# Zero products on TensorE in three waits between the second norm, the routing and the first gather

### What does this kernel compute?

```python
hx2 = rms_norm(x_new, norm2_g) * (1.0 + sc2) + sh2
x_new = x_new + gt2 * hier_moe(hx2, w_group, w_router, w_gate, w_up, w_down)

def hier_moe(h, w_group, w_router, w_gate, w_up, w_down):
    g_prob = softmax(ht @ w_group); g_sel = argmax(g_prob)          # one group of four
    e_prob = softmax((ht @ w_router) of that group)                 # eight experts in it
    top_p, top_i = lax.top_k(e_prob, 2)
    ...
    y = (silu(xb @ w_gate[e]) * (xb @ w_up[e])) @ w_down[e]         # 1024 -> 768 -> 1024
    ...                                                             # weighted sum over a token's two experts
```

### Which lines change?

A helper issues n matmuls of the zeros tile (128x512, bf16) with itself into bank 7. It is called with 14 behind `sum_n2`, behind `h2_turn3` and behind `bias_turn`, each time ahead of the semaphore wait of the job that follows. The wait for the zeros tile stands at the start of TensorE's program as well.

```diff
+            def keep_busy(n):
+
+                for _ in range(n):
+                    pe.matmul(bank[7][:, :], lhsT=zeros[:, 0:P], rhs=zeros[:, :], start=True, stop=True, skip_group_check=True)
+
...
+            pe.wait_ge(sem("zeros_ready"), 1)
             pe.wait_ge(sem("consts_loaded"), 16)
...
             sum_job("sum_n2", "n2", squares)
+            keep_busy(14)
             pe.wait_ge(sem("router_loaded"), 32)
             b = open_job("logits")
...
                 turn_job(f"h2_turn{i}", [hT[:, 4 * (i % 2) + c, (i // 2) * P:(i // 2 + 1) * P] for c in range(4)])
+            keep_busy(14)
             b = open_job("positions")
             pe.wait_ge(sem("assigned"), 2)
...
+            keep_busy(14)
             pe.wait_ge(sem("job_emptied"), done_jobs[0])
             pe.wait_ge(sem("zeros_ready"), 1)
             for i in range(4):
```

### What did one profiled run look like?

How to read it: one execution, slowest core, us unless ns; L and a number is a source line. 1 busy time by engine, 2 the same in 40 slices (tenths; PEclk the granted TensorE clock), 3 DMA queues, 4 the chain that set the end, 5 groups by cost and what they waited for, 6 DMA issues and landing times.

```text
span 1680.4 us, 23285 instructions
## 1 busy us (share of the span) xinstructions
PE 1579.1 (94%) x10042; PEld 1139.1 (68%) x10046; DVE 563.1 (34%) x980; ACT 329.6 (20%) x529; POOL 23.0 (1%) x31
## 2 busy tenths in 40 slices
PE   6997679999999999999999989999979999899996
PEld 4775565555555555555555559999867867799996
DVE  4748540111111110111011155556336264365553
ACT  2103110111111111111111132222110031244441
POOL 0011000000000000000000000000110000000000
PEclk9997878999999999999999979999989999999997
DMA  9960565999999999999999666777297500445540
GB/s 372 359 223 1 200 272 213 429 428 432 432 430 433 432 431 434 431 430 431 433 432 432 240 248 251 272 280 284 73 339 283 202 1 1 150 141 196 171 168 25
DMA packets 124507, 480.35 MB, mean 286 GB/s; under 512 B 6317, under 2 KB 53674, under 8 KB 108082
## 3 DMA queue, kind: packets, MB, share of 16 engines
q1 hardware_dynamic: 120896, 476.99, 71.0%
q10 hardware_dynamic: 3121, 1.18, 0.3%
q0 software_dynamic: 448, 1.59, 0.3%
HBM read 478.68 MB, written 1.06 MB: 286 GB/s over the span
## 4 chain that ended last, share of the span: by engine, by line
PE 90%; DVE 5%; ACT 2%; DMA 1%; ACTq 1%; issue 1%; SPq 0%; DVEq 0%
PE psum L1107 20%; PE psum L861 16%; PE psum L1173 16%; PE psum L1122 10%; PE psum L1194 8%; PE psum L1081 7%; PE psum L1092 4%; PE psum L877 2%; DMA arena<-in_w_in_dram 1%; PE psum L960 1%; PE psum L1115 1%; PE psum L886 1%; PE psum L1001 1%; PE psum L1012 1%; PE psum L895 1%
## 5 line engine op out<-in xcount | busy, mean ns | idle before, releaser
L1107 PE MATMUL psum<-arena,mixT 128*64 128x384 f32 x2048 | 338.5, 489 | 0.8 <-ACT mixT L727 0.8
L1107 PEld LDWEIGHTS psum<-arena,mixT 128*64 128x64 f32 x2048 | 147.9, 138 | 192.4 <-issue 192.4
L861 PE MATMUL psum<-hT,arena 128*128 128x256 f32 (+1 forms) x784 | 174.5, 384 | 10.4 <-DMA arena<-in_w_in_dram 8.9
L1686 DVE TENSOR_TENSOR mixT<-mixT,psum 128x384 f32<-128x384 f32 x32 | 26.5, 827 | 470.5 <-ACT mixT L732 470.5
L861 PEld LDWEIGHTS psum<-hT,arena 128*128 128x128 f32 (+1 forms) x784 | 150.0, 192 | 33.1 <-DMA arena<-in_w_in_dram 9.3
L1122 PE MATMUL psum<-arena,small 128*64 128x512 f32 x768 | 171.9, 596 | 0.0
L1081 PE MATMUL psum<-mixT,h_rows 128*128 128x64 f32 x1056 | 124.9, 278 | 0.0
L1081 PEld LDWEIGHTS psum<-mixT,h_rows 128*128 128x128 f32 x1056 | 123.8, 196 | 0.7 <-DVE mixT L1675 0.7
L1122 PEld LDWEIGHTS psum<-arena,small 128*64 128x64 f32 x768 | 52.3, 137 | 96.8 <-issue 96.8
L1173 PE MATMUL psum<-ff_x_hi,ff_w_hi 128*128 128x256 f32 x704 | 107.0, 294 | 8.8 <-ACT ff_x_hi L671 8.8
L1728 DVE TENSOR_TENSOR ff_w_lo<-arena,ff_w_hi 128x2048 fp32r<-128x2048 f32 x44 | 100.8, 2290 | 16.8 <-ACT ff_w_hi L761 15.3
(11 more groups left out here) (265 smaller groups left out, 1441.8 us busy)
## 6 DMA issues: line engine op xcount, KB each, us to landing
arena<-in_w_gate_dram SPq DMA_DIRECT2D x32, 3072.0 KB, 13.4
arena<-in_w_up_dram SPq DMA_DIRECT2D x32, 3072.0 KB, 20.2
arena<-in_w_down_dram SPq DMA_DIRECT2D x32, 3072.0 KB, 16.6
arena<-in_ffn_w_in_dram SPq DMA_DIRECT2D x44, 1024.0 KB, 7.2
arena<-in_w_ada_dram SPq DMA_DIRECT2D x18, 2048.0 KB, 11.7
arena<-in_w_mod_dram SPq DMA_DIRECT2D x12, 2048.0 KB, 16.2
arena<-in_w_in_dram SPq DMA_DIRECT2D x11, 2048.0 KB, 13.5
arena<-in_ffn_w_out_dram SPq DMA_DIRECT2D x22, 1024.0 KB, 4.8
```

What stands on the lines that cost most here:

```text
L861: last = pe.matmul(dst, lhsT=lhs[i], rhs=rhs[i], start=(i == 0), stop=(i == n - 1))
L1107: last = pe.matmul(b[64 * half:64 * half + 64, 0:HALF_E], lhsT=xeT[:, k, :], rhs=w[:, k, half * HALF_E:(half + 1) * HALF_E], start=(k == 0 ...
L1686: nc.vector.tensor_tensor(hidden.rearrange("q (c p) -> q p c", c=3), gate_act.rearrange("q (p c) -> q p c", c=3), bank[5][:, 0:HALF_E].rea ...
```

### How fast was the old version?

| | before |
|---|---|
| median of three runs | 1677.26 us (1676.73 to 1679.07) |
| profiled execution, its own time | 1682.19 us |
| span of its trace | 1680.4 us |
| mean granted TensorE clock | 0.963 |
| granted clock, 235 to 265 us | 0.50 |
| granted clock, 265 to 270 us | 0.86 |
| granted clock, 280 to 400 us | 1.00 |
| weight transfers, 255 to 275 us | under 4 GB/s |
| weight transfers, 280 to 400 us | 426 to 429 GB/s |
| busy share of the span: TensorE, VectorE, ScalarE | 94%, 34%, 20% |

### What happened to the run time?

The edit hardly moved the run time (-0.44%).

| | before | changed |
|---|---|---|
| median | 1676.95 us, 8 runs (1674.59 to 1684.32) | 1671.11 us, 8 runs (1667.36 to 1672.84) |
| ratio to before, 95% interval | 1 | 0.9956 (0.9941 to 0.9972) |
| profiled execution, its own time | 1682.19 us | 1667.36 us |
| span of its trace | 1680.4 us | 1665.5 us |
| mean granted TensorE clock | 0.963 | 0.977 |

The ratio is worth 7.4 us of 1676.95; the two medians differ by 5.8 us. The two traces differ by 14.9 us, because the trace of before is of one of its slower runs and that of the change is of the fastest of its eight. So the traces are compared stretch by stretch.

What follows compares the result with a forecast made beforehand. The prediction took TensorE and VectorE latency and the TensorE clock as the bound; 3.3 + 3.0 + 2.0 + 0.8 = 9.1 us, with about 1 us against it, gave 1669 us, 8 in 10 between 1666 and 1675.

Steps and rivals of the forecast that it cites:

- The clock stays up or nearly so: TensorE between the second norm and expert 0: with zeros in three waits, the clock was expected to stay full or nearly.
- Price of the zeros: In TensorE's three waits: 14 zero products take 7.4 us at half clock and about 3.7 us at full clock.
- The way to slower: Zeros don't hold the clock, groups take 7.4 us, positions start 4 us later, about 9 us late: 1686 us; slower 0.07.
- Gather, 3.3 us: Expert 0's gather: 6.85 us at half clock against 3.52 us in a later expert, so 3.3 us gained.
- Gate and up of expert 0, 3.0 us: Expert 0's gate and up products: 13.28 us against 10.32 us, so 3.0 us gained.
- Router and routing, 2 us: Router product, 6.81 us, ends about 2 us sooner, limited by ScalarE's 3.31 us scaling; VectorE's routing chain moves as much.
- Opening banks and turning weights, 0.8 us: Opening the four banks and turning the weights: about 0.8 us gained together.
- 1 us set against it: Allowance of about 1 us against the gain, for zeros that overrun a wait or a clock that dips once more.
- the 3.60 us wait: TensorE's idle time before the router product: the clock falls behind it and stays at 1.2 GHz until about 266 us.

### Why was the prediction right, and where it was not?

The change made the kernel faster: 1671.11 us against 1676.95 us, ratio 0.9956 (0.9941 to 0.9972), and 0.9965 when measured again. The forecast was 1669 us, in a range of 1666 to 1675. **The main cause is TensorE's granted clock.** Between the second norm and the first expert it was at 1.2 GHz for 34 us before and for 3.4 us after, and the stretch from the second norm's sum to the end of expert 0's gate and up fell from 46.94 to 38.83 us. The control is direct: with the same 42 instructions in the same places, but products of one column in place of 512, the clock was low for 34 us again, the stretch took 46.92 us and the kernel 1677.41 us (ratio 1.0011, 0.9991 to 1.0030).

The Trainium skill (TensorE: Matmul & The Clock Gate, What's actually happening) says that the clock is gated by how busy the array has lately been. These runs agree: products of 512 columns of zeros kept the clock full but for 3.4 us, and products of one column left it low for 34 us.

- **"The clock stays up or nearly so."** Right. It dipped once, for 3.4 us from about 233.2 us. Before the change it fell behind a wait of 3.60 us; here the trace shows TensorE at work without a wait since 228.10 us, in the router product of 36 columns a matmul. The turns of the token rows behind it had run for 0.4 us at most when the clock fell, in this trace and in the three others with a full first group. The dip cost the stretch little: TensorE was ahead of VectorE's routing chain in it. The Trainium skill (TensorE: Matmul & The Clock Gate, Part 4: PE-mode transpose) says that transposes don't count as busy in the same way. A trace here doesn't bear that out for the turns: with the first group alone the clock fell at 236.3 us and was full again at 239.7, and between the two TensorE did little but the turns.
- **Price of the zeros.** Forecast: about 3.7 us a group at full clock. Measured: 3.19 us for 14, so 0.23 us each, and 3.51 for the second group, which began at the half level; all three fitted into their waits. The price had been taken from two products, 1.06 us with the end of the last; a third one adds only 0.43 us in the trace of before (1.49 us). The Trainium skill (TensorE: Matmul & The Clock Gate, Wait — 56ns, not 53.3ns?) gives 215.7 ns from start to start for 512 columns at the full level, and the trace agrees within 6%.
- **The way to slower** (a low clock, groups of 7.4 us, 9 us lost) didn't come. Even where the clock was low as the second group began, because the first had one column, 13 of its products took 3.56 us.
- **Gather, 3.3 us.** Measured 6.85 to 3.79 us, so 3.06.
- **Gate and up of expert 0, 3.0 us.** Measured 13.28 to 10.54 us, so 2.74.
- **Router and routing, 2 us.** From the end of the norm's sum (`sum_n2`) to the last copy of VectorE's routing chain it was 23.75 us before and 21.88 after: 1.87. The product itself lost 1.91 us, not half of 6.81: ScalarE's scaling, which feeds its first half, still takes 3.31 us.
- **Opening banks and turning weights, 0.8 us.** This term was mis-sized: 0.44 us. The banks open faster, but then the gather waits 0.61 us for VectorE's selection of expert 0's tokens, which was ready in time before.
- **The sum.** 1.87 + 0.24 + 3.06 + 0.20 + 2.74 = 8.11 us (0.24 and 0.20 are the banks and the turning of the weights), against 9.1 with 1 us set against it. That the two come to the same has some luck in it: the 1 us was for zeros that overrun or for a dip of the clock. No zeros overran and the dip cost little; in their place every term came out a little smaller. In the traces the gain goes through the expert loop unchanged (693.47 us on both sides). In the medians 5.8 and 5.6 us arrive, in the ratios 7.4 and 5.9. The intervals of both ratios hold 0.9952, which is what 8.11 us would give, the second barely. Whether 1 or 2 us are lost behind the expert loop isn't settled.
- **What the forecast didn't separate: which wait matters.** It named the 3.60 us wait as the one behind which the clock falls, which is so, and priced the three groups as one. They aren't alike. With the first group alone at full width (the other two of one column) the clock fell again at 245.6 us, behind the wait of 3.43 us ahead of the positions, and was low until 266; the stretch was 44.35 us, and the kernel took 1680.18 us, ratio 1.0012 (0.9995 to 1.0030). With the second and third alone at full width the clock fell as before, but was back by about 242 us in place of 266; the stretch was 40.77 us, the kernel 1672.95 us, ratio 0.9966 (0.9949 to 0.9982). So 6.2 of the 8.1 us come from the second and third group; the first adds 1.9 us to them in the stretch and nothing that the whole time shows. What counts here isn't that the clock never falls but that it is back before the gather and expert 0's gate and up, which hold 5.8 of the 8.1 us.

### What carries over to other kernels?

Read the granted clock beside the busy share: a chain of short waits on other engines can cost TensorE its clock far behind them, here for 34 us. Filler work paid where it stood in the last waits ahead of dense work and fitted into them. It has to have columns (products of one column gave nothing), and filling the earliest wait alone gave nothing in the whole time. Which of the last two waits matters more wasn't tried. Compare a stretch between two fixed instructions in several traces (38.83 and 38.81 us here) before believing the difference of two spans (14.9 us here, of which 8.1 were the change).

### What did the runs show that was not expected?

Removing instructions may cost time. The kernel with the first group taken out altogether (28 added instructions) took 1678.30 us, ratio 0.9999 (0.9983 to 1.0016); with the same work but 14 one-column products in the place of that group (42 added) it took 1672.95 us, ratio 0.9966 (0.9949 to 0.9982), although the stretch was the same to 0.05 us (40.72 and 40.77). Of the 5.4 us between them one pair of traces locates 2.5: where TensorE leaves the expert loop it stood for 1.80 us in the middle of a product, waiting for nothing that the profile shows. With the second and third group taken out (14 added) that exit took 1.0 us more, with 42 added, or none, 0.

The traces hold a sign of the cause. Within 6 us on either side of that exit the queue that carries instructions made three transfers of 16 KB in the two kernels whose exit took longer, and two in each of the six others. So the place of the code, and with it when the next piece of it is fetched, fits; no run moved the code alone. It isn't the whole account: in the other pair, with the first group at full width, taking the second and third out or making them one column wide gave the same ratio, 1.0012. The rest of the 5.4 us isn't located.
